# Retention stage of a hybrid decoder layer: most PE transposes moved to DMA transposes, and the hand-over to the attention stage rearranged

## The diff under test

- The own tiles' transposes go to the DMA queue of SyncE, from SBUF to SBUF, with no PE work, no PSUM bank and no ACT copy: the rows of T = 17 to 31 (`x_dt`), k and q of the first 14 own tiles (`k_dt`, `q_dt`), and the gated result of the first 13 (`rb_dt`). The others stay on PE. Waits on a transpose become waits on the DMA's semaphore.
- The k and q projections of the last own tile (T = 31) go ahead, into the tile before it; the loads of the first attention group's K and V weights, which wait for them, are issued right behind.
- The second group's three weight blocks are no longer loaded together behind the first group's, but one by one at steps 3, 6 and 9 of the first group's 16 residues. The gains of q and k are loaded earlier.
- Two pairs of semaphores are joined to stay within their number.

```diff
+def by_dma(t):
+    return t < NT - 2
+
+def rb_by_dma(t):
+    return t < NT - 3
...
@@ seq_ret
-        ev += [(n + (3.0 if late else 0.5), "x_sq", T), (n + (9.3 if late else 1.7), "x_rs", T),
-               (n + (10.4 if late else 3.3), "x_sc", T), (h, "x_tr", T), (h + 0.6, "x_cp", T), (row_free(T), "x_in", T),
-               (b[T - 3] + (3.3 if T < NT + 3 else 6.0) if T >= 1 else n, "r_tab", T)]
+        if T == NT2 - 1:
+            p = b[T - 3]
+            ev += [(p + 5.0, "x_sq", T), (p + 10.9, "x_rs", T), (p + 12.0, "x_sc", T), (p + 13.4, "x_dt", T)]
+        else:
+            ev += [(n + (3.0 if late else 0.5), "x_sq", T), (n + (9.3 if late else 1.7), "x_rs", T),
+                   (n + (10.4 if late else 3.3), "x_sc", T)]
+            ev += [(h, "x_tr", T), (h + 0.6, "x_cp", T)] if T <= NT else [(n + (11.6 if late else 4.5), "x_dt", T)]
+        ev += [(row_free(T), "x_in", T), (b[T - 3] + (3.3 if T < NT + 3 else 6.0) if T >= 1 else n, "r_tab", T)]
...
+            kq = s if T < NT2 - 1 else b[T - 1] + 3.7
+            if T == NT2 - 2:
+                y = 3.5
+            ev += [(kq, "k", T), (kq + 2.0 + q, "q", T), (kq + 1.8, "k_rope", T), (kq + 4.1 + q, "q_rope", T),
+                   (kq + 4.6, "kf", T), (kq + 7.0 + q, "qf", T)]
+            if T == NT2 - 2:
+                q = 3.5
...
+            if by_dma(t):
+                ev += [(s + (18.9 if T == NT else 6.4), "k_dt", T), (s + 8.8 + q, "q_dt", T)]
+            else:
+                ev += [(s + 12.3 + y, "qk_tr", T), (s + 13.0 + y, "qk_cp", T)]
...
-                ev += [(s + 1.8, "w_first", 0), (s + 3.9, "w_first", 1), (s + 5.6, "w_first", 3), (s + 12.6, "w_first", 2)]
+                ev += [(kq + 3.8, "w_first", 0), (kq + 5.8, "w_first", 1), (s + 5.6, "w_first", 3), (b[T - 2] + 3.0, "gains", 0)]
...
-            dt = (0.3, 3.2, 3.3, 6.6, 6.7, 10.05, 10.7)
+            dt = (0.3, 3.2, 3.3, 6.6, 6.7, 9.2 if rb_by_dma(t) else 10.05, 10.7)
...
@@ Att
+                if g == 2 and r in (3, 6, 9):
+                    ev += [(at, "w_second", r // 3 - 1)]
...
@@ act_program, o_sq
             if t >= 1:
-                act.wait_ge(k.r_trb, t)
+                act.wait_ge(*rb_read(k, t - 1))
...
@@ pool_program
-        if what == "w_first" and i == 2:
-            pool.wait_ge(k.c_pool, 32)
-            pool.wait_ge(k.r_bg, 2 * NT)
-            load(k.wK[1][:], colw(k.w_in, 4608 + 512, 512), k.w_k[1])
-            load(k.wQ[1][:], colw(k.w_in, 3072 + 512, 512), k.w_q[1])
-            load(k.wV[1][:], colw(k.w_in, 6144 + 512, 512), k.w_v[1])
+        if what == "w_second":
+            if i == 0:
+                pool.wait_ge(k.c_pool, 32)
+                pool.wait_ge(k.r_bg, 2 * NT)
+                load(k.wK[1][:], colw(k.w_in, 4608 + 512, 512), k.w_k[1])
+            if i == 1:
+                load(k.wQ[1][:], colw(k.w_in, 3072 + 512, 512), k.w_q[1])
+            if i == 2:
+                load(k.wV[1][:], colw(k.w_in, 6144 + 512, 512), k.w_v[1])
...
@@ sp_program
+        if what == "x_dt":
+            if T == NT + 1:
+                sp.wait_ge(k.r_g, 1)
+            if T == NT + 6:
+                sp.wait_ge(k.r_g, 3)
+            sp.wait_ge(k.n_xn, T + 1)
+            sp.dma_start_transpose(out=k.hT_own[:, :, (T - NT) * 128:(T - NT + 1) * 128], in_=k.xn[T % 3][:]).then_inc(k.x_dT[T % 3], 16)
+        if what == "k_dt":
+            t = T - NT
+            sp.wait_ge(k.r_kf, T + 1)
+            if t == 0:
+                sp.wait_ge(k.r_st, 2)
+            if t >= 2:
+                sp.wait_ge(k.r_o, 2 * (t - 1))
+            sp.dma_start_transpose(out=hv(k.qkT[t % 2][:, 512:1024], 4, 128), in_=k.kf[T % 2][:]).then_inc(k.r_qkdT[t % 2], 16)
+        if what == "q_dt":
+            t = T - NT
+            sp.wait_ge(k.r_qf, t + 1)
+            sp.dma_start_transpose(out=hv(k.qkT[t % 2][:, 0:512], 4, 128), in_=k.qf[t % 2][:]).then_inc(k.r_qkdT[t % 2], 16)
+        if what == "rb_dt":
+            t = T - NT
+            sp.wait_ge(k.r_rb, 4 * (t + 1))
...
+            o = t % 4 * 128
+            sp.dma_start_transpose(out=k.actT4[:, t // 4, :, o:o + 128], in_=k.rb[:]).then_inc(k.r_rbdT[t % 2], 16)
+        if what == "gains":
+            for U in (NT2 - 2, NT2 - 1):
+                sp.wait_ge(*x_turned(k, U))
+            sp.dma_start(out=k.kgs[:], in_=bcast_rows(k.k_gs, 768)).then_inc(k.c_gain, 16)
+            sp.dma_start(out=k.qgs[:], in_=bcast_rows(k.q_gs, 768)).then_inc(k.c_gain, 16)
```

More of the change, by code:

```diff
@@ L106, in seq_ret @@
         else:
-            f, g = b[T + 1], b[T + 2]
+            t, f, g = T - NT, b[T + 1], b[T + 2]
             q, y = (10.2, 13.7) if T == NT else (0.0, 0.0)
@@ L112, in seq_ret @@
                        (s + 20.6, "st_cp", 0), (s + 21.2, "rbf", NT)]
+            kq = s if T < NT2 - 1 else b[T - 1] + 3.7
[5 more added lines that the diff above has]
+                q = 3.5
             if T < NT2 - 1:
                 ev += [(s + 5.9 + q, "kd", T)]
[L115 to L118, removed]
+            if by_dma(t):
+                ev += [(s + (18.9 if T == NT else 6.4), "k_dt", T), (s + 8.8 + q, "q_dt", T)]
+            else:
+                ev += [(s + 12.3 + y, "qk_tr", T), (s + 13.0 + y, "qk_cp", T)]
+            ev += [(s + 3.75 + q, "v0", T), (s + 5.75 + q, "v1", T), (s + 8.3 + y, "g0", T),
+                   (s + 10.6 + y, "g1", T), (s + 5.6 + q, "v_cp", T), (s + 10.1 + y, "silu0", T),
+                   (s + 12.3 + y, "silu1", T), (s + 12.5 + y, "gn", T)]
             if T < NT2 - 1:
@@ L130, in seq_ret @@
                 dt = (7.4, 10.0, 10.1, 11.4, 11.5, 13.6, 14.2)
-            ev += [(late + x, w, T) for x, w in zip(dt, ("o_sq", "o_t", "o_pow", "o_rs", "rb", "rb_tr", "rb_cp"))]
+            ev += [(late + x, w, T) for x, w in zip(dt, ("o_sq", "o_t", "o_pow", "o_rs", "rb", "rb_dt" if rb_by_dma(t) else "rb_tr", "rb_cp")) if w != "rb_cp" or not rb_by_dma(t)]
         if NT <= T < NT2 - 1:
@@ L279, in pt_users @@
 def pt_users():
-    uses = [w for w in SEQ if w[0] in ("rb_tr", "qk_tr", "tr", "ob_tr") or w[0] == "x_tr"]
+    uses = [w for w in SEQ if w[0] in ("x_tr", "rb_tr", "qk_tr", "tr", "ob_tr")]
     return dict(zip(uses[1:], uses[:-1]))
@@ L557, in sems @@
         self.c_bg = s("c_bg")
-        self.c_gmlp = s("c_gmlp")
-        self.c_gple = s("c_gple")
+        self.c_gnorm = s("c_gnorm")
         self.x_in = [s("x_in%d" % i) for i in range(4)]
@@ L567, in sems @@
         self.n_hT = s("n_hT")
+        self.x_dT = [s("x_dT%d" % i) for i in range(3)]
         self.w_rk = s("w_rk")
@@ L606, in sems @@
         self.r_aT = s("r_aT")
+        self.r_rbdT = [s("r_rbdT%d" % i) for i in range(2)]
+        self.r_qkdT = [s("r_qkdT%d" % i) for i in range(2)]
         self.w_k = [s("w_k%d" % i) for i in range(2)]
@@ L636, in sems @@
         self.m_tr = s("m_tr")
-        self.m_cp = s("m_cp")
         self.m_out = [s("m_out%d" % i) for i in range(2)]
@@ L642, in sems @@
         self.w_ro_s = s("w_ro")
-        self.w_tro = s("w_tro")
-        self.w_tao = s("w_tao")
+        self.w_tro = self.w_rq
+        self.w_tao = self.w_rk
         self.w_ao_s = s("w_ao")
@@ L687, in pt_copied @@
     if what == "qk_tr":
-        return k.r_qkT, i - NT + 1
+        return k.r_qkT, i - (NT2 - 2) + 1
     if what == "rb_tr":
-        return k.r_aT, i - NT + 1
+        return k.r_aT, i - (NT2 - 3) + 1
     return k.b_cp, ATT.copy_no[use]
@@ L696, in e_turned, with x_turned, qk_read, qk_turned @@
     return k.e_dT[i % 2], 16 * (i // 2 + 1)
+def x_turned(k, T):
+    return (k.n_hT, T + 1) if T <= NT else (k.x_dT[T % 3], 16 * ((T - NT - 1) // 3 + 1))
+def qk_read(k, t):
+    return (k.r_qkdT[t % 2], 32 * (t // 2 + 1)) if by_dma(t) else (k.r_trqk, t - (NT - 2) + 1)
+def qk_turned(k, t):
+    return (k.r_qkdT[t % 2], 32 * (t // 2 + 1)) if by_dma(t) else (k.r_qkT, t - (NT - 2) + 1)
+def rb_read(k, t):
+    return (k.r_rbdT[t % 2], 16 * (t // 2 + 1)) if rb_by_dma(t) else (k.r_trb, t - (NT - 3) + 1)
 def rows_turned(k, t):
@@ L829, in pe_program @@
                 pe.wait_ge(k.w_rk, 16)
-            pe.wait_ge(k.n_hT, T + 1)
+            pe.wait_ge(*x_turned(k, T))
             if T >= 1:
@@ L868, in pe_program @@
         if what == "s":
-            pe.wait_ge(k.r_qkT, t + 1)
+            pe.wait_ge(*qk_turned(k, t))
             pe.wait_ge(k.r_R, state_count(min(T, NT2 - 2)))
@@ L1001, in pe_program @@
             if i == 0:
-                pe.wait_ge(k.w_tro, 32)
+                for t in (NT - 5, NT - 4):
+                    pe.wait_ge(*rb_read(k, t))
+                pe.wait_ge(k.w_tro, 16 + 32)
                 pe.wait_ge(k.b_vc, len(ATT.steps))
@@ L1014, in pe_program @@
             if i == 0:
-                pe.wait_ge(k.w_tao, 32)
+                pe.wait_ge(k.w_tao, 16 + 32)
                 pe.wait_ge(k.b_E, 6 * NT)
@@ L1113, in act_program @@
                 act.wait_ge(k.n_sd, T - 1)
-            if T >= NT + 3:
+            if T == NT + 3:
                 act.wait_ge(k.n_tr, T - 2)
+            if T > NT + 3:
```

(39 more changed lines are left out.)

## The computation

```python
def hybrid_layer(x, ...):
    h = rmsnorm(x, g_mix)
    z = h @ w_in
    rq, rk, rv, rg, aq, ak, av, gl = jnp.split(z, IN_OFFSETS, axis=-1)
    rq = rotate(rq.reshape(B, S, 4, 128), ret_freq)
    rk = rotate(rk.reshape(B, S, 4, 128), ret_freq) * (128 ** -0.5)
    rv = rv.reshape(B, S, 4, 256)
    y = retention_chunkwise(rq, rk, rv)          # chunks of 128 rows, a state carried from chunk to chunk
    y = rmsnorm(y, ret_gn.reshape(4, 256)).reshape(B, S, 1024)
    ret_branch = (jax.nn.silu(rg) * y) @ w_ret_out
    ...                                          # dilated window attention, 3 head groups, merged
    x = x + (gate_r * ret_branch + gate_a * att_branch) @ w_o
    x = x + jnp.square(jax.nn.relu(rmsnorm(x, g_mlp) @ w_up)) @ w_down
    return x + jax.nn.sigmoid(rmsnorm(x, g_ple) @ w_ple_gate) * (p_i @ w_ple_proj)
```

## Baseline

| what | us |
|---|---|
| median of 3 runs | 1574.75 |
| lowest of 3 runs | 1572.09 |
| the profiled execution's own time | 1571.55 |
| its span, slowest core (5) | 1570.4 |
| spans of the 8 cores | 1551.4 to 1570.4 |
| PE busy in the span | 1473.5 (94%) |
| POOL, DVE, ACT busy in the span | 772.1, 696.6, 660.4 |

### Profiler output for the unedited kernel

One profiled execution on the slowest core, in us unless ns is written; L12 is line 12 of the kernel. 1 busy time (PEld: TensorE's weight loads), 2 busy tenths in 40 slices (PEclk: granted clock), 3 DMA queues, 4 the chain that ended last, 5 costly groups with the idle time before them and its releaser, 6 DMA issues.

```text
span 1570.4 us, 28373 instructions; the slowest of 8 cores (1551.4 to 1570.4 us)
## 1 busy us (share of the span) xinstructions
PE 1473.5 (94%) x8160; PEld 753.5 (48%) x8160; DVE 696.6 (44%) x1172; ACT 660.4 (42%) x2144; POOL 772.1 (49%) x801
## 2 busy tenths in 40 slices
PE   4989999979999899999889999988999999999998
PEld 2445555546666555555434444433444444444443
DVE  3635566636565777777722333320320310411444
ACT  3835555557676666677622222222013012022322
POOL 3736666656666777866521221245125035045444
PEclk9999999989999999999989999999999999999999
DMA  7980111291111722466592214298320331201544
GB/s 182 209 185 24 39 51 52 48 158 52 46 48 47 150 90 74 121 126 134 105 156 81 53 36 87 52 147 137 55 52 3 54 54 15 40 14 20 121 121 116
DMA packets 132453, 131.68 MB, mean 84 GB/s; under 512 B 52432, under 2 KB 111696, under 8 KB 132304
## 3 DMA queue, kind: packets, MB, share of 16 engines
q0 software_dynamic: 45808, 48.93, 20.9%
q1 hardware_dynamic: 86496, 80.94, 18.9%
HBM read 150.19 MB, written 19.14 MB: 108 GB/s over the span
## 4 chain that ended last, share of the span: by engine, by line
PE 77%; DMA 8%; DVE 5%; issue 4%; ACT 3%; POOL 2%; DVEq 0%; SPq 0%; ACTq 0%; POOLq 0%
PE pz L746 45%; PE ps L746 22%; PE pt L751 3%; PE po L746 2%; DMA sb_wb<-w_in 2%; DMA sb_actT<-sb_xnE 2%; DVE sb_tB L1377 1%; ACT sb_tB L1188 1%; DVE sb_qkf L1403 1%; DMA sb_xt<-x_own 1%; DMA sb_rtb<-rtabs 1%; DMA sb_oTg<-scr_o 1%; PE ps L947 1%; POOL sb_kf L1570 1%; PE po L967 1%
## 5 line engine op out<-in xcount | busy, mean ns | idle before, releaser
L746 PE MATMUL pz<-sb_wb,sb_hT_own 128*128 128x512 bf16 x1664 | 392.9, 381 | 0.1
L1542 POOL TENSOR_TENSOR sb_aT<-sb_rl 128x512 bf16<-128x512 f32 x128 | 133.4, 1045 | 245.1 <-ACT sb_rl L1102 245.0
L746 PEld LDWEIGHTS pz<-sb_wb,sb_hT_own 128*128 128x128 bf16 x1664 | 176.6, 113 | 137.3 <-issue 2.6
L746 PE MATMUL pz<-sb_actT,sb_wu 128*128 128x512 bf16 x1024 | 224.1, 381 | 6.6 <-ACT sb_rl L1102 4.6
L746 PE MATMUL ps<-sb_wdn,sb_aT 128*128 128x512 bf16 x1024 | 223.9, 379 | 2.0 <-DVE sb_x_t L1472 2.0
L1102 ACT ACTIVATE sb_rl<-pz 128x512 f32<-128x512 f32 x128 | 76.4, 597 | 320.3 <-PE pz L746 308.4
L1653 POOL TENSOR_TENSOR sb_tA<-sb_tA,sb_tB 128x512 f32<-128x512 f32 x85 | 127.5, 1500 | 101.0 <-DVE sb_tB L1377 98.4
L746 PEld LDWEIGHTS pz<-sb_actT,sb_wu 128*128 128x128 bf16 x1024 | 100.6, 98 | 129.4 <-issue 10.3
L1472 DVE TENSOR_TENSOR sb_x_t<-ps,sb_x_t 128x512 f32<-128x512 f32 x64 | 44.0, 691 | 265.9 <-PE ps L746 265.9
L746 PEld LDWEIGHTS ps<-sb_wdn,sb_aT 128*128 128x128 bf16 x1024 | 100.1, 98 | 123.1 <-issue 2.5
L746 PE MATMUL pz<-sb_wb,sb_hT_pre 128*128 128x512 bf16 x464 | 116.4, 396 | 26.6 <-DVE sb_rtB L1299 12.4
(11 more groups left out here) (197 smaller groups left out, 2270.1 us busy)
## 6 DMA issues: line engine op xcount, KB each, us to landing
sb_wb<-w_in POOLq DMA_DIRECT2D x15, 1024.0 KB, 20.9
sb_tab<-atabs SPq DMA_DIRECT2D x69, 128.0 KB, 2.7
scr_att<-sb_ut SPq DMA_DIRECT2D x32, 264.0 KB, 2.1
sb_xt<-x_pre SPq DMA_DIRECT2D x16, 512.0 KB, 8.6
sb_xt<-x_own SPq DMA_DIRECT2D x16, 512.0 KB, 4.1
sb_wu<-w_up POOLq DMA_DIRECT2D x8, 1024.0 KB, 12.6
sb_wdn<-w_down POOLq DMA_DIRECT2D x8, 1024.0 KB, 17.0
y<-sb_ot SPq DMA_DIRECT2D x16, 512.0 KB, 3.0
```

The lines of the kernel that those rows point to most:

```text
L746: ins = pe.matmul(out, l, r, start=(i == 0), stop=(i == n - 1))
L1542: pool.tensor_tensor(out=k.aT[:, j, tg * 512:(tg + 1) * 512], in0=k.rl1[u % 2][:], in1=k.rl1[u % 2][:], op=ALU.mult).then_inc(k.e_aT, 1)
```

## Expected

PE was taken to bound the own tiles of retention, working without a break. From 1574.75 us, 19 for transposes and 6 for the hand-over were taken, about 1550; predicted 1549.5 us, range 1539 to 1565.

## Measured

Run time went down by 0.74%.

| | before | after |
|---|---|---|
| median, us | 1573.69 (3 runs, 1572.09 to 1574.75) | 1561.78 (4 runs, 1561.55 to 1563.68) |
| ratio | | 0.9926, 95% interval 0.9911 to 0.9941 |
| span of the profiled slowest core, us | 1570.4 | 1560.6 |
| PE busy, us | 1473.5 | 1447.4 |

Faster by 11.9 us, less than half of the 25 us forecast.

The account below looks back on a forecast made before the run.

Parts of the forecast that it names:

- The price of the transposes on PE: In the own tiles of retention, eight transposes hold PE 0.45 us; 42 groups give 19 us, period 13.2 to about 11.9.
- a DMA transpose of the rows or of q and k: In the own tiles, these results are wanted much later than 3 us behind their making.
- The link through the gated result's buffer: In each own tile, buffer free about 223.7, ACT's squares about a microsecond before 224.84; costs ACT some tenths, hidden by DVE.
- The two parts were added up as if they did not meet: Over the whole kernel, 19 us from transposes and 6 us from the hand-over were both subtracted from 1574.75.
- The worth of the hand-over: From retention to attention, 5.6 + 1.7 + about 1 us of waiting goes, part returns; counted as 6 us.
- the known 2.76 us wait of the first attention items: At the hand-over, this wait grows, as the items' chain through ACT, DVE and POOL has less to hide behind.
- The rival: Transposes queue on SyncE, land in 6 us or more; PE waits 2 to 4 us in 16 tiles; about 1607 us, chance 0.04.

## Afterwards

### Why the prediction was too high, and what of it was right

In what follows, the stretch is the one that the change touches, from the first matmul of the retention state to the first output matmul of attention, on the median of the 8 cores of one profiled execution; it took 240.2 us before and 232.1 after. The hand-over is the second part of the change: k and q of the last tile early, the loads of the attention weights right behind them.

The main cause of the small gain, in one sentence: a DMA now reads the gated result out of its only buffer, ACT's next squares had to wait for that read, and the wait reached PE through the fixed orders of ACT and DVE; with the squares written elsewhere the ratio fell from 0.9926 to 0.9873, 8.3 us.

- **The price of the transposes on PE: right.** Eight transposes held PE for 0.45 us, 42 groups 19 us, and the tile period was to fall from 13.2 to 11.9 us. In the early tiles it is 11.90 us. With the transposes alone, and ACT's squares moved out of the way of their reads, the stretch shrank by 16.8 us (240.2 to 223.4) and the ratio was 0.9886. PE waited nowhere for a DMA transpose of the rows or of q and k, as forecast.

- **The link through the gated result's buffer: the step that failed.** The prediction named it as the tightest one and dismissed it: made at 220.6, read 3.1 us later, squares at about 223.8, "some tenths" for ACT, hidden by DVE's order. Two terms of this were short. The read starts late: SyncE issues in a fixed order, the transpose of q stands ahead of that of the gated result and waits for POOL, and each issue holds the queue for 1.2 us, so in six of the 13 tiles of the slowest core the buffer came free 2.0 + 3.1 = 5.1 us behind the complete result, and ACT stood for over 2 us, which PE mostly did not feel. And the read is not always 3.1 us: in three middle tiles it took 4.3 or 4.4, and in these PE waited. In one of these the result was ready at 211.8, its transpose was issued at 214.1 and ACT went on at 218.7. Nor did DVE's order hide such a wait, it passed it on: the state update stands behind the step that needs the squares, so PE waited for the state 9.7 us in five tiles of the slowest core, the last of them the subject of the next point (8.9 to 12.1 us over the cores), and not at all before the change. With the squares written to two other tiles that nobody reads at that time, everything else as in the changed kernel, these waits fell to 0.5 us, the stretch from 232.1 to 221.2 us and the ratio from 0.9926 to 0.9873. That is 0.0053 x 1572.7 = 8.3 us, give or take some 4, of the 13.1 that were missing (25 less 11.9).

- **The two parts were added up as if they did not meet: wrong.** In the stretch the transposes alone brought 14.0 us (240.2 to 226.2) and the hand-over alone 3.8; together they brought 8.1, and not 17.8. The hand-over moves the weight loads to just where the last gated result is read by DMA. That transpose took 10.5 us to land on the slowest core (10.1 to 12.5 over the cores) where the median took 3.1, at a DMA share of 1.16 to 1.20; behind it PE stood for 4.5 us and then ran eight matmuls in 3.62 us at a granted clock of 0.50, the level of 1.2 GHz. Without the hand-over the same transpose landed after 3.0 us and the slowest of the 13 after 5.2 us on the slowest core. With that one transpose back on PE, and the hand-over kept, the stretch was 226.8 us. So the wait through the buffer is dear mainly because of the hand-over: moving the squares shortened the stretch by 10.9 us with the hand-over in place and by 2.8 us without it (226.2 to 223.4; 4.4 by the mean of the cores). The Trainium skill, DMA: Bandwidth & Descriptors, section "Issuing engines are not separate DMA queues", says that DMAs of all issuing engines end up on the same 16 DMA engines and interleave; by that rule, the trace agrees: a transpose issued by SyncE landed late beside loads issued by GpSimd.

- **The worth of the hand-over: too large by a factor of 1.6 to 3.** Forecast were 6 us. With all transposes on PE it brought 3.8 us in the stretch and a ratio of 0.9988, 1.9 us. The wait for weights of up to 5.6 us did go. But the prediction let only the known 2.76 us wait of the first attention items remain; the last tiles' gated results, of which PE waited for one by 0.4 us before, came out with 2.9 and 1.4 us, and the first of these two waits, 3.0 us, stands in the changed kernel as well.

- **The rival: right in kind, wrong in size.** The strongest way to the other side was that the transposes queue on SyncE and hold ACT's squares, DVE and at last PE, by 2 to 4 us in each of 16 tiles. That is the mechanism that ran. On the slowest core it cost 1.1 to 1.6 us in four middle tiles and 4.5 us in one, so it took back a large part of the gain and did not turn it.

- **Where the sum ends.** Forecast 19 + 6 = 25 us; measured 11.9. The 1561.8 us lie inside the stated 1539 to 1565, near the upper end, by the mechanism that the forecast had dismissed. With the squares moved out of the way the kernel is 20.0 us faster (1572.7 to 1552.7). What the other 5 us are is not shown. The traces offer the hand-over's missing 2 to 4 us and the last read, which still lands after 12.6 us on one core and then holds the gated result itself (3.3 us on PE, and again 3.47 us for eight matmuls). The intervals, some 2.5 us to either side, do not part these two.

### What to carry to other kernels

When a transpose or a copy goes from an engine to a DMA, its price is no longer its own time but when its source buffer comes free: find who writes that buffer next, add the place in the issuing queue to the landing time, and follow that writer's wait through the fixed order of every engine behind it. Where the next writer only needs somewhere to put data that nobody reads, as the output of a sum of squares, give it a tile that is dead at that time; here this brought 8.3 us on top of the 11.9 of the change itself. Two changes that each move a DMA must be laid on one time axis before their gains are added: here 14.0 and 3.8 us made 8.1. The Trainium skill, DMA: Bandwidth & Descriptors, section "Rules for kernel authors", advises to issue a DMA early and wait on its semaphore late; by that rule, the trace agrees: the same read, waited for some 7 us later, no longer held PE in the middle tiles.

### What the runs showed of the hardware that was not expected

- A DMA transpose holds the issuing queue much longer than a plain load: on the slowest core 1.19 to 1.26 us in most cases and up to 2.12 (2.67 on another core), against 0.33 us in the median for a load of 128 or 512 KB. The four transposes of a tile, some 4.9 us, are over a third of its 11.9 us.
- The landing time of a DMA transpose between two SBUF tiles is not fixed, and was longer beside other loads: of 128x1024 elements the median was 3.1 us for the gated result but 4.6 us for the rows, which are issued right behind the load of new rows, and 10.1 to 12.5 us for the last gated result beside weight loads.
- The 56 DMA transposes of the changed kernel's retention stage raised the packets under 512 bytes from 52432 to 97232 in the whole kernel. The early tiles kept their period of 11.9 us all the same.
